# The meta tokens' share of a windowed attention in 128 rows by 64 columns, and another order of the work before the feed-forward part

## What was changed

The meta tokens' values and probabilities are held in all 128 rows: `meta_values` is set to zero once and filled in its last 32 rows, and the transposes take 128 columns of probabilities that end with the meta tokens' 32. The product is split in two of 64 columns (16 matmul records of 32 x 128 become 32 of 128 x 64). The calls of all four engines' lists from the key projections to the first gate unit stand in another order, and so do loads; a wait is added in `log_decay`.

```diff
-        meta_values = alloc("meta_values", [2 * META, 4 * DH])
+        meta_values = alloc("meta_values", [P, 4 * DH])
-        pt_meta = alloc("pt_meta", [2 * META, 2 * P])
+        pt_meta = alloc("pt_meta", [P, 2 * P])
...
             if c == 1:
                 dve.wait_ge(own_kdec, 1)
+            elif 1 < c < LAST_CHAIN:
+                dve.wait_ge(kdec_ready, c - 1)
...
             for g in range(2):
-                ins = nc.tensor.transpose(bank[0:2 * META, B_MIXED, (2 + g) * P:(3 + g) * P], pairs[g][:, P:P + 2 * META], ident)
+                ins = nc.tensor.transpose(bank[:, B_MIXED, (2 + g) * P:(3 + g) * P], pairs[g][:, 2 * META:P + 2 * META], ident)
...
-            nc.vector.tensor_copy(pt_meta[:], bank[0:2 * META, B_MIXED, 2 * P:4 * P]).then_inc(pt_meta_out, 1)
+            nc.vector.tensor_copy(pt_meta[:], bank[:, B_MIXED, 2 * P:4 * P]).then_inc(pt_meta_out, 1)
...
                 if head % 2 == 0:
-                    c = slice(g * P, (g + 1) * P)
-                    nc.tensor.matmul(bank[:, B_MIXED, c], pt_meta[:, c], meta_values[:, c], start=True, stop=False,
-                                     skip_group_check=True)
+                    for i in range(2):
+                        nc.tensor.matmul(bank[i * CH:(i + 1) * CH, B_MIXED, g * P:(g + 1) * P],
+                                         pt_meta[:, g * P + i * CH:g * P + (i + 1) * CH], meta_values[:, g * P:(g + 1) * P],
+                                         start=True, stop=False, skip_group_check=True)
...
-            by_head = meta_values[:].rearrange("p (g j d) -> p g j d", g=2, j=2)
+            by_head = meta_values[P - 2 * META:P, :].rearrange("p (g j d) -> p g j d", g=2, j=2)
...
+                nc.vector.memset(meta_values[:], 0.0)
# TensorE's list
-                key_proj(pe, 0, 0)
-                key_proj(pe, 1, 0)
-                key_proj(pe, 0, 1)
-                key_proj(pe, 1, 1)
+                keys_of(0)
+                keys_of(1)
+                q_transposes(pe)
                 k_transposes(pe)
-                q_transposes(pe)
-                keys_of(EDGE)
+                key_proj(pe, EDGE, 0)
+                scores(pe, 0)
                 rank_transpose(pe, 0)
-                scores(pe, 0)
+                key_proj(pe, EDGE, 1)
                 keys_of(3)
+                scores(pe, 1)
                 logits(pe, 0)
-                scores(pe, 1)
                 prob_transposes(pe, 0)
                 keys_of(4)
                 own_decays(pe)
...
+                weighted_values(pe, 1)
                 logits(pe, 1)
-                weighted_values(pe, 1)
...
+                decay_sums(pe, 0)
+                rank_transpose(pe, 2)
+                prob_transposes(pe, 3)
                 key_proj(pe, 7, 0)
-                prob_transposes(pe, 3)
-                rank_transpose(pe, 2)
-                decay_sums(pe, 0)
# VectorE's list
+                carry_copy(dve)
                 key_out(dve, 0)
-                split_x_hi(dve, nc.vector.tensor_copy, 0)
                 keys_copy(dve)
                 key_out(dve, 1)
-                split_x_lo(dve, 0)
...
                 row_max(dve, 0)
+                values_copy(dve)
                 rank_rest(dve, 0)
-                carry_copy(dve)
...
                 key_out(dve, 4)
-                values_copy(dve)
...
# the loads' list
-                sp.dma_start(carry_sb, setup[:, 0:2 * P]).then_inc(carry_in, 16)
...
                 load_x(sp, 2)
+                sp.dma_start(carry_sb, setup[:, 0:2 * P]).then_inc(carry_in, 16)
+                load_xt(sp, 4)
+                load_xt(sp, 3)
                 load_x(sp, 3)
-                load_xt(sp, 3)
-                load_xt(sp, 4)
```

More of the change, by code:

```diff
@@ L1326, in _ @@
                 units(5)
-                units(N_KG + 1)
+                units(N_KG + 0)
                 units(6)
                 units(7)
-                units(N_KG + 0)
                 units(N_KG + 2)
+                units(N_KG + 1)
                 load_x(sp, 0)
-                sp.dma_start(carry_sb, setup[:, 0:2 * P]).then_inc(carry_in, 16)
                 load_x(sp, 1)
@@ L1337, in _ @@
                 load_x(sp, 2)
+                sp.dma_start(carry_sb, setup[:, 0:2 * P]).then_inc(carry_in, 16)
+                load_xt(sp, 4)
+                load_xt(sp, 3)
                 load_x(sp, 3)
-                load_xt(sp, 3)
-                load_xt(sp, 4)
                 units(N_GG + 1)
                 load_x(sp, 4)
+                load_xt(sp, 6)
+                sp.dma_start(gwb[:], gw).then_inc(gw_in, 16)
+                units(N_GG + 2)
                 load_xt(sp, 5)
                 load_x(sp, 5)
-                load_xt(sp, 6)
                 load_x(sp, 6)
@@ L1348, in _ @@
                 load_xt(sp, 8)
-                units(N_GG + 2)
                 load_xt(sp, 9)
-                sp.dma_start(gwb[:], gw).then_inc(gw_in, 16)
                 units(N_GG)
@@ L1456, in _ @@
                 prefix_sum(pe, 1)
-                key_proj(pe, 8, 0)
                 decay_sums(pe, 1)
-                key_proj(pe, 8, 1)
-                keys_of(9)
+                keys_of(8)
+                key_proj(pe, 9, 0)
                 prefix_sum(pe, 2, (1,))
@@ L1464, in _ @@
                 logits(pe, 3)
+                key_proj(pe, 9, 1)
                 prefix_sum(pe, 3)
-                keys_of(10)
+                key_proj(pe, 10, 0)
                 decay_sums(pe, 2)
+                key_proj(pe, 10, 1)
                 keys_of(11)
+                rank_transpose(pe, 4)
                 prefix_sum(pe, 4, (1,))
-                rank_transpose(pe, 4)
                 prefix_sum(pe, 4, (0,))
@@ L1478, in _ @@
                 prefix_sum(pe, 6, (1,))
+                logits(pe, 5)
                 prefix_sum(pe, 6, (0,))
-                logits(pe, 5)
                 prefix_sum(pe, 7)
@@ L1486, in _ @@
                 prefix_sum(pe, 8, (0,))
+                prefix_sum(pe, 9)
                 rank_transpose(pe, 6)
@@ L1489, in _ @@
                 logits(pe, 6)
-                prefix_sum(pe, 9)
+                key_proj(pe, 16, 1)
                 gg(0, 1)
                 gg(1, 1)
-                key_proj(pe, 16, 1)
                 gg(2, 1)
-                gg(3, 1)
+                decay_sums(pe, 5)
                 rank_transpose(pe, 7)
-                decay_sums(pe, 5)
                 gg(0, 0)
@@ L1501, in _ @@
                 gg(2, 0)
+                gg(3, 1)
+                rank_transpose(pe, LAST_CHAIN)
+                gg(3, 0)
+                logits(pe, LAST_CHAIN)
                 prefix_sum(pe, 10, (1,))
-                rank_transpose(pe, LAST_CHAIN)
                 prefix_sum(pe, 10, (0,))
-                logits(pe, LAST_CHAIN)
+                decay_sums(pe, GROUPS - 1)
                 prefix_sum(pe, 11)
-                decay_sums(pe, GROUPS - 1)
-                gg(3, 0)
+                gv(0, 0)
+                gv(1, 0)
                 edge_decay(pe)
-                gv(0, 0)
-                gv(0, 1)
                 prefix_sum(pe, PRE - 2, (1,))
@@ L1514, in _ @@
                 prefix_sum(pe, PRE - 1)
-                gv(1, 0)
+                gv(0, 1)
                 gv(1, 1)
+                edge_sum(pe)
                 gv(2, 0)
-                edge_sum(pe)
+                sum_transposes(pe)
+                gv(3, 0)
                 gv(2, 1)
-                gv(3, 0)
-                sum_transposes(pe)
+                mix_transposes(pe, 0)
                 gv(3, 1)
+                mix_transposes(pe, 1)
                 first_state(pe, 0)
@@ L1525, in _ @@
                 first_state(pe, 2)
-                mix_transposes(pe, 0)
-                mix_transposes(pe, 1)
                 first_state(pe, 3)
@@ L1536, in _ @@
                 out_part(2, 0)
+                out_part(3, 0)
                 mix_transposes(pe, 2)
+                mix_transposes(pe, 3)
                 out_part(2, 1)
-                out_part(3, 0)
+                out_part(3, 1)
                 out_part(4, 0)
-                mix_transposes(pe, 3)
                 out_part(5, 0)
@@ L1544, in _ @@
                 out_part(7, 0)
-                out_part(3, 1)
                 out_part(4, 1)
+                out_part(5, 1)
                 out_part(6, 1)
                 norm2_transposes(pe, 0)
-                out_part(5, 1)
                 out_part(7, 1)
@@ L1639, in _ @@
                 squares(act, 3)
-                act.wait_ge(c_in, 16 * CONST_LOADS)
-                gq_copy(act)
                 rank_copy(act, 0)
@@ L1645, in _ @@
                 gates(act, 0)
-                split_xt_hi(act, 5)
+                act.wait_ge(c_in, 16 * CONST_LOADS)
+                gq_copy(act)
                 probs_out(act, 0)
                 exps(act, 1)
+                split_xt_hi(act, 5)
+                split_xt_hi(act, 6)
+                own_exps(act)
+                squares(act, 5)
```

(153 more changed lines are left out.)

## The program it belongs to

```python
hn = rms_norm(h, norm1_w[l])
proj = hn @ w_in[l]
sq, sk, sv, gq, gk, gv, gg, glr = jnp.split(proj, bounds, axis=-1)
swa_out = swa_sink_attention(...)          # below
log_a = jax.nn.log_sigmoid(glr @ gla_gate_w2[l] + gla_gate_b[l]) / 16
gla_o = chunk_causal_gla(gq, gk, gv, log_a, valid)
mix = jnp.concatenate([swa_out, rms_norm(gla_o, gla_norm_w[l]) * jax.nn.silu(gg)], axis=-1) @ w_out[l]
h = h + mix
hn2 = rms_norm(h, norm2_w[l])
h = h + (jax.nn.silu(hn2 @ w_gate[l]) * (hn2 @ w_up[l])) @ w_down[l]
return rms_norm(h[:, 64:], final_norm_w)

# in swa_sink_attention, per chunk of 64 queries:
keys = [meta chunk, previous chunk, own chunk]      # values likewise
s = einsum(qb, keys) * 64 ** -0.5                    # masked
m = maximum(max(s), sink)
p = exp(s - m); p = p / (sum(p) + exp(sink - m))
o = einsum(p, vals)
```

## The kernel as it stood

| quantity | before |
|---|---|
| time, median of 2 runs | 410.06 us (409.91 to 410.2) |
| time of the profiled execution | 410.07 us |
| its span on the slowest core (core 2) | 408.0 us |
| spans of the eight cores | 404.5 to 408.0 us |
| TensorE matmul busy | 394.0 us (97%) |
| VectorE, ScalarE, GpSimd busy | 259.8, 221.7, 24.0 us |
| TensorE busy in 0 to 10 us / 240 to 395 us / 395 to 408 us | 5.97 / 155.00 / 6.00 us |
| DMA, mean over the span | 171 GB/s |
| TensorE's share of the chain that ended last | 84% |
| copies of the keys by VectorE (lines 932 and 935) | 42.50 to 43.52 us |

### One profiled run, no edit

The page is one execution under the profiler, slowest core; times in us unless marked ns, Lnnn a source line. Parts: engine busy times, 40 slices in busy tenths (PEclk is TensorE's granted clock), DMA queues, the critical chain, the costliest instruction groups (busy, mean ns, idle before and its releaser), DMA issues.

```text
span 408.0 us, 5839 instructions; the slowest of 8 cores (404.5 to 408.0 us)
## 1 busy us (share of the span) xinstructions
PE 394.0 (97%) x2209; PEld 332.5 (82%) x2209; DVE 259.8 (64%) x393; ACT 221.7 (54%) x351; POOL 24.0 (6%) x48
## 2 busy tenths in 40 slices
PE   6999999999999999999999999999999999999993
PEld 2779989897899787888887888888888888889982
DVE  2666877778887876768877655455455446446425
ACT  3666687685686665836546544445444444534304
POOL 0002011011011200200100000000000000000001
PEclk9999998999999999999999999999999999999998
DMA  7999544545654429337173975555556565553002
GB/s 200 269 287 303 182 132 135 161 156 169 194 206 126 127 61 299 107 108 208 50 228 143 292 223 179 184 198 191 176 201 197 168 202 191 174 199 108 0 2 103
DMA packets 21771, 69.76 MB, mean 171 GB/s; under 512 B 2800, under 2 KB 4080, under 8 KB 21744
## 3 DMA queue, kind: packets, MB, share of 16 engines
q1 hardware_dynamic: 21024, 68.33, 53.0%
q10 hardware_dynamic: 720, 1.05, 1.0%
HBM read 68.33 MB, written 1.05 MB: 170 GB/s over the span
## 4 chain that ended last, share of the span: by engine, by line
PE 84%; DVE 6%; DMA 3%; issue 2%; SPq 2%; ACT 2%; POOL 0%; POOLq 0%; ACTq 0%; DVEq 0%
PE bank L335 25%; PE bank L337 25%; PE bank L336 25%; DMA stage<-in_w 3%; PE bank L1249 1%; DVE xt_lo L443 1%; PE bank L687 1%; DVE w_lo L312 1%; SPq L448 1%; PE bank L849 1%; PE bank L854 1%; DVE x_in L1182 1%; PE bank L587 1%; PE bank L820 1%; ACT state L1156 1%
## 5 line engine op out<-in xcount | busy, mean ns | idle before, releaser
L312 DVE TENSOR_TENSOR w_lo<-stage,w_hi 128x1024 fp32r<-128x1024 f32 x48 | 58.7, 1225 | 49.0 <-ACT w_hi L303 48.8
L303 ACT ACTIVATE w_hi<-stage 128x1024 fp32r<-128x1024 f32 x48 | 50.8, 1059 | 62.1 <-PE bank L337 62.1
L335 PE MATMUL bank<-w_hi,xo_lo 128*128 128x512 f32 (+1 forms) x192 | 71.4, 372 | 4.4 <-DVE w_lo L330 2.8
L337 PE MATMUL bank<-w_hi,xo_hi 128*128 128x512 f32 (+1 forms) x192 | 70.6, 368 | 0.0
L336 PE MATMUL bank<-w_lo,xo_hi 128*128 128x512 f32 (+1 forms) x192 | 70.6, 368 | 0.0
L312 DVE TENSOR_TENSOR wkg_lo<-stage,wkg_hi 128x1024 fp32r<-128x1024 f32 x26 | 31.7, 1224 | 29.6 <-ACT wkg_hi L303 29.6
L335 PEld LDWEIGHTS bank<-w_hi,xo_lo 128*128 128x128 f32 x192 | 36.2, 188 | 12.8 <-DVE w_lo L330 3.8
L303 ACT ACTIVATE wkg_hi<-stage 128x1024 fp32r<-128x1024 f32 x26 | 27.3, 1056 | 25.5 <-PE bank L337 25.5
L337 PEld LDWEIGHTS bank<-w_hi,xo_hi 128*128 128x128 f32 x192 | 36.2, 188 | 6.1
L336 PEld LDWEIGHTS bank<-w_lo,xo_hi 128*128 128x128 f32 x192 | 36.2, 189 | 5.7
L335 PE MATMUL bank<-wkg_hi,xt_lo 128*128 128x272 f32 (+1 forms) x128 | 39.6, 309 | 0.0
(11 more groups left out here) (209 smaller groups left out, 721.2 us busy)
## 6 DMA issues: line engine op xcount, KB each, us to landing
stage<-in_w SPq DMA_DIRECT2D x86, 512.0 KB, 4.6
x_in<-in_x SPq DMA_DIRECT2D x16, 512.0 KB, 4.5
xt_in<-in_xt SPq DMA_DIRECT2D x14, 512.0 KB, 4.6
stage<-in_w ACTq DMA_DIRECT2D x4, 256.0 KB, 7.8
stage<-in_w SPq DMA_DIRECT2D x4, 256.0 KB, 9.5
x_own<-in_x SPq DMA_DIRECT2D x2, 512.0 KB, 8.0
out<-x_own SPq DMA_DIRECT2D x4, 256.0 KB, 2.3
stage<-in_w SPq DMA_DIRECT2D x2, 408.0 KB, 7.3
```

The lines of the kernel that those rows point to most:

```text
L303: ins = nc.scalar.activation(hi, stage[n % STAGE][:, c], ACT.Copy)
L312: ins = nc.vector.tensor_tensor(lo, stage[n % STAGE][:, c], hi.bitcast(F32), ALU.subtract)
L335: nc.tensor.matmul(o, a_l, b_h, start=first, stop=False)
L337: return nc.tensor.matmul(o, a_h, b_h, start=False, stop=last)
```

## Timing with the edit

New time over old: 0.993, so faster.

| | before | after |
|---|---|---|
| time, median | 409.91 us (13 runs) | 407.94 us (14 runs) |
| median of the runs within 1.5% of the fastest | 409.78 us (12 runs) | 407.11 us (9 runs) |
| fastest run | 408.88 us | 406.1 us |
| profiled execution, and its span on the slowest core | 410.07 / 408.0 us (core 2) | 408.0 / 405.9 us (core 5) |
| spans of the eight cores | 404.5 to 408.0 us | 402.0 to 405.9 us |

The ratio of after to before is 0.993, with a 95% interval from 0.9903 to 0.9958: 2.9 us less, with 1.7 to 4.0 us as the bounds.

What follows compares the result with a forecast made beforehand. The prediction took TensorE to bound the kernel, busy for 394.0 of 408.0 us. Product 1.8, order 0.9 and clock 0.7, less 0.2 for transposes and copy, gave 3.2 us off, so 406.9 us, range 404.5 to 409.7 us.

Steps and rivals of the forecast that it cites:

- TensorE bounds the kernel: Whole kernel: TensorE is busy 394.0 of 408.0 us, so gains before the gate unit move the end almost one for one.
- The product in 128 rows by 64 columns: Attention steps: the meta tokens' product falls from 0.82 to 0.38 us a step, 1.8 us less in four steps.
- wider transposes: Transposes of the probabilities and the copy of 128 rows: should cost TensorE under 0.2 us, counted against the gain.
- The order: TensorE's waits: 0.4 us before the first meta product goes, waits of 0.6 and 0.5 us count half; 0.9 us gained.
- no new wait would come at the scores: Attention scores: they come earlier, but 1.5 us of key projection covers the 1.0 us copies of the keys.
- The clock: From 60 to 64 us, after the first step: the low clock costs 1.7 us; four chances in ten it goes, counted 0.7 us.
- The strongest way to the other side: Tighter order gives TensorE two or three gaps of about 1 us and a second 1.7 us clock drop; about 411.5 us.

## Afterwards

### Why the prediction was right, and where a step was off

The main cause of the gain is the meta tokens' product in the array's form of its neighbours. With that change alone the kernel took 406.64 and 406.66 us beside 410.37 and 410.61 us of the kernel before, and on cores without a low clock it shortened the stretch that holds the attention's four steps from 36.88 to 34.75 us, and the time from the start of that stretch to the end from 364.7 to 362.8 us. The whole change took 0.993 of before, and brought that time to 362.0 us. So the product gives 1.9 of the 2.7 us that don't depend on the clock; the other 1.9 us of the 3.8 us between the times with the product alone and those before are not traced to it.

Without the clock the forecast's terms come to 2.5 us (1.8 + 0.9 - 0.2), against these 2.7 us. The sum is that near in part by luck: the product's term was too small and the order's too large.

**TensorE bounds the kernel, and what it gains before the first gate unit moves the end.** Right. The product gave 2.1 us in its stretch and 1.9 us at the end; TensorE had no idle time from 240 to 385 us in any of the cores, before or after.

**The product in 128 rows by 64 columns: forecast 0.44 us a step, 1.8 us in all, less 0.2 us for wider transposes.** The direction was right and the size short by a quarter (2.1 us measured, 1.6 us forecast), but the place was wrong. The forecast priced a product of 128 x 64 like its neighbours at 0.38 us a step and left the neighbours alone. In fact the product takes 0.37 + 0.22 = 0.59 us, and the eight neighbours behind each half fall from 0.38 to 0.23 us. More than half of what the old form cost (0.30 of 0.53 us) lay in the matmuls that followed it, under another line. With the rows alone changed, to 128 x 128, the attention's second step takes 1.40 us, with the columns alone changed, to 32 x 64, 1.48 us, with both 1.05 us, with neither 1.58 us: each of the three forms that differ from the neighbours' keeps these at 0.38 us. The Trainium skill says, in TensorEngine Tiling (Array Packing), section Key Properties, that changing the tiling mode drains TensorE. The four step times agree that a change of form costs time, and they show it on the matmuls behind the change; that it is a drain, no run here shows. The transposes of 32 and of 128 columns both hold the chain for 0.22 us, so the 0.2 us set against the gain was not there.

**The order: forecast 0.9 us of waits.** Measured 0.5 us with the order alone, on four cores of one execution, and 0.8 us on top of the new product. The forecast counted one old wait as gone and two as halved; in fact those of 0.4, 0.6 and 0.5 us all went and so did one of 0.3 us that it had not listed, while one of 1.0 us, where a rank transpose waits for VectorE's `glr`, and one of 0.2 us came. That makes 1.8 - 1.2 = 0.6 us, between the two measured values. That no new wait would come at the scores was right; on one core of eight the transposes of the probabilities waited 0.4 us. Moving the copy of the values alone, within the old order, earned nothing: TensorE waited 0.3 us for the first `log_decay` instead and the stretch became 37.04 us. The whole change moves `log_decay` forward too, and in its trace neither of these two waits is left.

**The clock: forecast 0.7 us, as four chances in ten of 1.7 us.** The half clock behind the attention's first step, between 58 and 64 us, was on five of eight cores in one profile of the kernel before and on one of eight in another, and on none of sixteen with the new product (eight with it alone, eight with the whole change). It costs 1.4 us where it comes. More executions of one chip point the same way: among the cores not on a lower clock throughout, the mean clock was 0.992 or less on 18 of 40 with the kernel before, on 3 of 24 with the new order alone and on none of 24 with the new product alone. But the mean doesn't tell where the clock fell; a fall in the first 16 us lowers it as much (to 0.991 on one core of the kernel before). So that the new product keeps the low clock away is likely but not shown: the cores of one run aren't independent, and with the old product in other forms or another order it came on only one of 22 cores whose clock was otherwise full, and on three of ten whose clock was 0.81. The wait in front of it is not needed: with the new order alone two of those ten fell to 0.50 though TensorE had been busy without a gap for 26 us. What brings the fall on one core and not on the next stays open.

**What the sum left out.** The slowest core sets the time, and in the profile after it was one whose first operands came late: it waited 2.7 us, then ran on a clock of 0.50 to 0.67 from 12 to 20 us. The unchanged kernel shows the same kind of fall on one core (0.62 and 0.53 from 10 to 14 us), so it doesn't need the change, but a core like that set the end of the profiled execution (405.9 us, where the next took 404.3 us). The nine times within 1.5% of the fastest lie between 406.1 and 409.2 us with 407.1 us as their median, beside the forecast 406.9 us; how much of their spread these falls make was not measured.

**The strongest way to the other side,** two or three gaps of 1 us and a second fall of the clock, came true in one part: one gap of 1.0 us. The old waits that went come to 1.8 us. The fall of the clock on the slowest core after lies near the start and not at the gap.

### What to carry to other kernels

When small matmuls of different rows or columns alternate, price the change of form and not the product alone: read the group behind it as well, and try the odd one in its neighbours' rows and columns, padded with zeros, even if it then has more instructions. Change rows and columns together; here the rows alone gave 0.44 us and the columns alone 0.38 us of the 2.13 us that both gave. To tell an effect of 1 or 2 us on eight cores, measure on every core from a point behind the first loads, since the start and the clock differ by as much from core to core.

### What the runs showed of the hardware that was not expected

Eight matmul records of 128 x 64 hold the chain for 0.38 us behind a product of 32 x 128, of 128 x 128 or of 32 x 64, and for 0.23 us behind one of 128 x 64. A core's granted clock fell from 0.81 to 0.50 between 62 and 66 us though its TensorE had been busy for all of the 26 us before, with the alternating short matmuls of the attention just ahead; in two profiles of one and the same kernel, the one before, a fall to 0.50 at this place came on five cores of eight and on one of eight.
